# First weight parts rounded ahead of the norm, layer tables prepared ahead, and another order of the first loads

## The chip, the cores and the metric

The kernel runs on one core of a Trainium2 chip. The metric is the device time of one execution in microseconds; the number to forecast is the median over several runs. A profiled execution gives the trace from which the rows below are read.

## The reference, cut to what matters

Two blocks of two layers each, on 256 tokens of width 1024, all in float32. In the first block each layer is:

```
mod = silu(c) @ ada_w[l] + ada_b[l]              # six vectors of 1024
h = rmsnorm(x, norm1_g[l]) * (1 + sc1) + sh1
x = x + g1 * token_mix(h, positions, w_in[l], ...)   # proj = h @ w_in, a recurrence, attention with rotary
h = rmsnorm(x, norm2_g[l]) * (1 + sc2) + sh2
x = x + g2 * grouped_moe(h, w_router, ...)           # 16 experts, 2 chosen per token
```

The lower bounds of the recurrence's gate are a softmax over the two layers of `hg_lb_logits`. The second block (a recurrent layer, an attention layer, each with an MLP) is not touched by the change.

## The kernel before, in words

Activations lie transposed, 128 partitions by 8 tiles of 256 tokens (`x_t`, `h_t`). Weights stream through a ring of six slots of 2 MB (`ring`); SP issues every load in program order on one queue, each behind a wait for the last use of its slot. TensorE, ScalarE and VectorE each run one long program, and semaphores with named steps (`P0`, `A0`, `V0` in the prologue; `PE`, `AC`, `DV` in the layers) order them.

*Weights of w_in* are multiplied as a sum of three products of rounded numbers. A part is 128 columns (`W_PARTS`; parts 0 to 3 are unit 0, the columns of f). ScalarE rounds it (`round_part`, step `hi{n}`, L1579) into one of four places in slot 5; VectorE subtracts the rounded part from the original, in place (`rest_of_part`, step `lo{n}`, L2111). The activation h is split likewise, in two halves of four tiles: `h hi0`, `h hi1` on ScalarE (L1587), `h lo0`, `h lo1` on VectorE (L2123). The first part has its own order of products (`first_tile`, L999, L1002, L1006): 8 products hi by hi, 8 lo by hi, 8 hi by lo; the other parts (L896 to L898) take the three in turn for each tile.

*Prologue.* SP issues five small loads (columns, constants, router, router bias, positions; L730 to L735), all on the semaphore `loaded`, then four units of the modulation weights of layer 0 with x behind the first of them (L747, L749). Every engine waits for all five small loads before it does anything with inputs. ScalarE: silu(c), square of x, sine of the angles, a table load and the exponent for the lower bounds, the root for the first norm, a copy of the condition rows. VectorE: the conditions spread into a buffer, the position angles (L2023 to L2043), the lower bounds (L2048 to L2068), then a wait for the columns. TensorE: a condition row for units 0 and 1 (L943), the norm's sum of squares (L958), rows 2 and 3, then the rows turned into columns (L950). VectorE reduces these (L2017), adds the bias (L2074) and enters the loop over the two layers.

*Start of a layer.* VectorE copies the layer's tables `lp`, `lbl`, the modulation, and refills two condition buffers (L2098 to L2103), waits for the root (step `next norm`), and makes h in two halves: a product with the root for four tiles (L2081), then four scale-and-shift instructions (L2084). Then come `lo0`, `h lo0`, `h lo1`, `lo1`. ScalarE rounds `h hi0`, `h hi1`, then parts 0 to 3. At the end of layer 0, ScalarE squares x (L1714), TensorE sums the squares (L1282), and ScalarE takes the root for the next layer; the weights of layer 1 are issued once the expert rows are back (L767).

The wait that stands ahead of the first product:

```
pe.wait_ge(AC.sem, AC.at("hi0", l))
pe.wait_ge(AC.sem, AC.at("h hi1", l))
```

Of the kernel before, what the change touches and what calls it, by code (L numbers as in the profile page):

```python
# [23 lines left out]
P = 128  # L24
# [299 lines left out]
def act_steps():  # L324
    s = ["h hi0", "h hi1", "hi0", "hi1", "hi2", "hi3"]
# [23 lines left out]
def dve_steps():  # L349
    s = ["h1 0", "h1 1", "lo0", "h lo0", "h lo1", "lo1"] + low("f1") + low("q0") + ["fk"] + low("q1") + low("v1")  # L350
# [134 lines left out]
def program(nc, xT, positions, cols, consts, ext, w):  # L485

    pe1, act1, dve1 = pe_jobs(), act_steps(), dve_steps()
    with ExitStack() as ctx:
# [166 lines left out]

        loaded = sem("inputs_loaded")
# [15 lines left out]
        DV = Steps(sem("dve_done"), dve1)  # L672
        MA = Turns(sem("moe_act_done"), MOE_ACT, 0)
# [55 lines left out]
        def _(sp):  # L729
            sp.dma_start(par[:, :], cols).then_inc(loaded, 16)  # L730
            sp.dma_start(con[:, :], consts).then_inc(loaded, 16)
            sp.dma_start(wr, w["w_router"].rearrange("(k p) n -> p k n", p=P)).then_inc(loaded, 16)
            sp.dma_start(rbias, w["router_bias"].rearrange("(a n) -> a n", a=1).to_broadcast([P, NE]))\
                .then_inc(loaded, 16)
            sp.dma_start(posi[:, :], positions.to_broadcast([P, T])).then_inc(loaded, 16)  # L735
# [10 lines left out]
            for u in range(EARLY):  # L746
                sp.dma_start(flat_slot(u, SLOT), unit_rows(ada[0], D * 512 * u, SLOT)).then_inc(ring_full[u % SLOTS], 16)  # L747
                if u == 0:
                    sp.dma_start(x_t, xT).then_inc(x_loaded, 16)  # L749
            for l in range(2):  # L750
# [168 lines left out]
        def _(pe):  # L919
# [18 lines left out]
            pe.wait_ge(loaded, 16 * 5)  # L938
# [15 lines left out]
            for u in range(EARLY):  # L954
                if u == 2:
                    pe.wait_ge(A0.sem, A0.at("sq"))
                    for k in range(KT):
                        ins = pe.matmul(banks[6][:, 0:T], ones, h_t[:, k, :], start=(k == 0), stop=(k == KT - 1))  # L958
                    ins.then_inc(P0.sem, P0.one("norm"))
                pe.wait_ge(ring_full[u % SLOTS], 16 * (u // SLOTS + 1))  # L960
                condition_row(u, slot(u, KT, 512), EARLY, cond_now, LATE - 1).then_inc(P0.sem, P0.one(f"row{u}"))
            pe.wait_ge(A0.sem, A0.at("rows"))
            to_columns(banks[5], first_rows).then_inc(P0.sem, P0.one("columns"))
            for l in range(2):
# [44 lines left out]
                def split_tiles(name):  # L1009

                    b = job(name)
                    for i, n in enumerate(parts_of(name)):
# [3 lines left out]
                        pe.wait_ge(DV.sem, DV.at(f"lo{n}", l))  # L1016
# [523 lines left out]
        def _(act):  # L1540
            act.wait_ge(V0.sem, V0.at("zeros"))
            act.wait_ge(loaded, 16 * 5)
# [11 lines left out]
            act.activation(first_rows, banks[7][:, :], ACT.Copy).then_inc(A0.sem, A0.one("rows"))  # L1554

# [7 lines left out]
            for l in range(2):  # L1563
                def emptied(name, out, func, rows=P, width=512, **kw):
# [6 lines left out]
                    for n in parts_behind(name):  # L1571
                        round_part(n)

                def round_part(n):

                    u = W_PARTS[n][1]
                    s = AT[u] % MIX_SLOTS
                    act.wait_ge(ring_full[s], l * (16 * PER_LAYER[s]) + 16 * ((s < EARLY) + AT[u] // MIX_SLOTS + 1))
                    act.activation(w_hi(n), w_unit(n, ring), ACT.Copy).then_inc(AC.sem, AC.one(f"hi{n}"))  # L1579
# [8 lines left out]
                for n in range(PARTS):  # L1588
                    round_part(n)
# [7 lines left out]
                def fill(name):  # L1597
# [5 lines left out]
                    elif name == "kr":  # L1603
# [4 lines left out]
                        for n in parts_behind(name):  # L1608
                            round_part(n)
# [387 lines left out]
        def _(dve):  # L1997
# [8 lines left out]
            dve.wait_ge(loaded, 16 * 5)  # L2006
# [14 lines left out]

            ang, n = mix[:, 2 * T:3 * T], mix[:, 3 * T:4 * T]
# [54 lines left out]
            def modulated(src, gain_scale, shift, r, V, names):  # L2077

                for i, name in enumerate(names):
                    half = slice(4 * i, 4 * i + 4)  # L2080
                    tt(h_t[:, half, :], src[:, half, :], heads(r, 4), ALU.mult)  # L2081
                    dve.drain()
# [13 lines left out]
            for l in range(2):  # L2096
                bank = lambda name: bank_of[name]
                nc.vector.tensor_copy(lp[:, :], par[:, bass.ds(l * LP, LP)])  # L2098
                nc.vector.tensor_copy(lbl[:, :], lbs[:, bass.ds(l * (2 * HH), 2 * HH)])
                nc.vector.tensor_copy(mod[:, 0:2 * KT], modn[:, 0:2 * KT])  # L2100
                condition(cond_now, LATE - 1, cact[:, 0:KT])
                condition(cond_next, AU - 1, cact[:, bass.ds(l * KT, KT)])
# [5 lines left out]
                def rest_of_part(n):  # L2108

                    dve.wait_ge(AC.sem, AC.at(f"hi{n}", l))  # L2110
                    tt(w_unit(n, ring_lo), w_unit(n, ring), as_f32(w_hi(n)), ALU.subtract)\  # L2111
                        .then_inc(DV.sem, DV.one(f"lo{n}"))

                def rest_of(job):

                    for n in parts_of(job):
                        rest_of_part(n)

                rest_of_part(0)
# [5 lines left out]
                rest_of_part(1)  # L2125
# [462 lines left out]
```

## Time and profile before

| | |
|---|---|
| median of 3 runs | 2008.97 us (2007.92 to 2010.44) |
| profiled execution, its own time | 2012.4 us |
| its span in the trace | 2010.8 us |
| mean granted TensorE clock | 0.957 of full speed |
| TensorE busy | 1846.0 us, 92% |
| VectorE busy | 675.8 us, 34% |
| ScalarE busy | 591.5 us, 29% |

Busy time is a share of the whole span. Each stage has limits of its own, so what a change in one stage does is read from the order of time in that stage, from which wait ends last there. The profiled execution is one run; its own time is 1.6 us more than its span.

### The profile page before, as it was taken

The numbers are of one execution on the slowest core, as the hardware profiler recorded it, in microseconds if no ns is written. First come the engines' busy times: TensorE is split into PE (matmuls) and PEld (weight loads), VectorE is DVE, ScalarE is ACT, GpSimd is POOL, SyncE is SP. The second block draws the span as 40 slices with busy tenths as digits, with TensorE's granted clock in tenths as the row PEclk, the third lists the DMA queues.
The fourth block names the chain that finished last, engine by engine and source line by source line (L and its number), as shares of the span: only waits on it lengthen the run. The fifth ranks groups of instructions, "written<-read, shape, count | busy, mean of one in ns | idle before, by whom it ended". The sixth has DMA issues, their size and how long they took to land.

```text
span 2010.8 us, 26693 instructions
## 1 busy us (share of the span) xinstructions
PE 1846.0 (92%) x11077; PEld 1309.6 (65%) x11080; DVE 675.8 (34%) x1189; ACT 591.5 (29%) x988; POOL 66.9 (3%) x136
## 2 busy tenths in 40 slices
PE   4999996989995999997999995999899999898998
PEld 2888685323333888684333334766699988588998
DVE  4583413000003583513000004313355551516554
ACT  2335311111113325311111112141254423525443
POOL 0000001100001000001101000000000000000000
PEclk8999997999997999997999997999899999998999
DMA  9669653999976665753999947879944553133540
GB/s 391 256 265 394 269 241 120 421 428 427 428 308 232 252 256 226 299 228 145 427 428 427 412 173 282 340 312 428 384 185 167 182 194 120 69 126 129 195 178 21
DMA packets 52732, 541.04 MB, mean 269 GB/s; under 512 B 6817, under 2 KB 11169, under 8 KB 21665
## 3 DMA queue, kind: packets, MB, share of 16 engines
q1 hardware_dynamic: 42656, 505.66, 62.4%
q0 software_dynamic: 9984, 34.09, 4.6%
q8 instruction: 67, 1.10, 0.2%
q14 instruction: 25, 0.20, 0.0%
HBM read 589.53 MB, written 29.62 MB: 308 GB/s over the span
## 4 chain that ended last, share of the span: by engine, by line
PE 82%; DMA 8%; DVE 6%; ACT 2%; DVEq 1%; issue 1%; SPq 0%; POOL 0%; POOLq 0%; ACTq 0%; PEldq 0%
PE bank L933 15%; PE bank L1230 14%; PE bank L896 9%; PE bank L897 9%; PE bank L898 9%; PE bank L1254 6%; DMA ring<-in_w_up 5%; PE bank L943 3%; PE bank L1060 1%; PE bank L1338 1%; PE bank L1426 1%; DMA ring<-in_ada 1%; PE bank L1359 1%; DMA ring<-in_lru_w_out 1%; PE bank L1208 1%
## 5 line engine op out<-in xcount | busy, mean ns | idle before, releaser
L896 PE MATMUL bank<-split_x,split_w 128*128 128x256 f32 x1024 | 292.3, 285 | 1.1 <-DVE split_w L2401 1.1
L897 PE MATMUL bank<-split_x,split_w 128*128 128x256 f32 x1024 | 291.9, 285 | 0.0
L898 PE MATMUL bank<-split_x,split_w 128*128 128x256 f32 x1024 | 291.8, 285 | 0.0
L896 PEld LDWEIGHTS bank<-split_x,split_w 128*128 128x128 f32 x1024 | 198.9, 194 | 2.9 <-DVE split_w L2401 2.9
L897 PEld LDWEIGHTS bank<-split_x,split_w 128*128 128x128 f32 x1024 | 198.9, 194 | 0.0
L898 PEld LDWEIGHTS bank<-split_x,split_w 128*128 128x128 f32 x1024 | 198.8, 194 | 0.0
L2283 DVE TENSOR_TENSOR hidden<-cqkv,bank 128x256 f32<-128x256 f32 x46 | 19.4, 421 | 523.7 <-ACT cqkv L1681 523.7
L2401 DVE TENSOR_TENSOR split_w<-ring,split_w 128x1024 fp32r<-128x1024 f32 x128 | 156.3, 1225 | 94.7 <-ACT split_w L1794 94.7
L933 PE MATMUL bank<-h_t,ring 128*128 128x256 f32 x736 | 164.5, 385 | 11.9 <-DVE h_t L2084 8.1
L933 PEld LDWEIGHTS bank<-h_t,ring 128*128 128x128 f32 x736 | 141.2, 193 | 35.9 <-DVE h_t L2084 9.3
L1794 ACT ACTIVATE split_w<-ring 128x1024 fp32r<-128x1024 f32 x128 | 133.8, 1049 | 94.4 <-PE bank L898 91.4
L896 PE MATMUL bank<-hx_hi,ring_lo 128*128 128x256 f32 (+1 forms) x528 | 151.8, 287 | 0.0
L897 PE MATMUL bank<-hx_lo,ring_lo 128*128 128x256 f32 (+1 forms) x528 | 149.2, 283 | 0.0
L898 PE MATMUL bank<-hx_hi,ring_lo 128*128 128x256 f32 (+1 forms) x528 | 149.2, 282 | 0.0
L1230 PE MATMUL bank<-ring,h_t 128*64 128x512 f32 x576 | 130.1, 596 | 7.6 <-DMA ring<-in_w_up 5.2
L943 PE MATMUL bank<-ring,hidden 128*32 128x512 f32 x832 | 100.8, 625 | 18.8 <-DMA ring<-in_ada 18.8
L2111 DVE TENSOR_TENSOR ring_lo<-ring,ring_lo 128x1024 fp32r<-128x1024 f32 x76 | 88.2, 1200 | 86.2 <-ACT ring_lo L1579 86.2
L1254 PE MATMUL bank<-ring,mix 128*64 128x512 f32 x512 | 115.9, 594 | 1.2 <-ACT mix L1686 1.2
L1230 PE MATMUL bank<-mix,h_t 128*64 128x512 f32 x448 | 103.3, 604 | 3.8 <-DMA mix<-in_w_up 3.8
L1230 PE MATMUL bank<-ring,cqkv 128*64 128x512 f32 x448 | 103.3, 604 | 3.4 <-DMA ring<-in_w_up 3.4
L896 PEld LDWEIGHTS bank<-hx_hi,ring_lo 128*128 128x128 f32 (+1 forms) x528 | 99.8, 189 | 0.8 <-issue 0.5
L897 PEld LDWEIGHTS bank<-hx_lo,ring_lo 128*128 128x128 f32 (+1 forms) x528 | 99.9, 189 | 0.6 <-issue 0.5
(351 smaller groups left out, 2322.9 us busy)
## 6 DMA issues: line engine op xcount, KB each, us to landing
ring<-in_ada SPq DMA_DIRECT2D x48, 2048.0 KB, 12.2
ring<-in_w_down SPq DMA_DIRECT2D x32, 2048.0 KB, 16.6
ring<-in_w_gate SPq DMA_DIRECT2D x32, 2048.0 KB, 13.1
ring<-in_w_up SPq DMA_DIRECT2D x32, 2048.0 KB, 18.3
ring<-in_mlp_w SPq DMA_DIRECT2D x32, 2048.0 KB, 7.7
ring<-in_w_in SPq DMA_DIRECT2D x16, 2048.0 KB, 11.9
mix<-in_w_gate SPq DMA_DIRECT2D x14, 2048.0 KB, 15.6
mix<-in_w_up SPq DMA_DIRECT2D x14, 2048.0 KB, 20.1
```

The lines of the kernel that those rows point to most:

```text
L896: pe.matmul(out, hi, x_hi, start=start, stop=False, **kw)
L897: pe.matmul(out, hi, x_lo, start=False, stop=False, **kw)
L898: return pe.matmul(out, lo, x_hi, start=False, stop=stop, **kw)
L933: ins = pe.matmul(bank[0:width, place * T:place * T + T], w_ap[:, k, c0:c0 + width], rhs[:, k, :], start=(k == 0), stop=(k == nk - 1))
L943: ins = pe.matmul(banks[7][g:g + 32, :], cond[:, k, at - j:at - j + 32], unit[:, k, :], start=(j == 0 and k < 4), stop=(j == n - 1 and k > ...
L1060: ins = pe.matmul(b[:, P * h:P * h + P], ks[:, h, P * t:P * t + P], qs[:, h, P * t:P * t + P], start=True, stop=True)
L1208: ins = pe.transpose(banks[5 + k // 4][:, P * (k % 4):P * (k % 4) + P], raws[r % 3][:, P * k:P * k + P], ident)
L1230: ins = pe.matmul(banks[n % 2][CAP * g:CAP * g + CAP, :].rearrange("p (u c) -> p u c", u=2), xT[:, k, :], gu[:, :, k, 256 * g:256 * g + 25 ...
L1254: ins = pe.matmul(banks[2 + n % 2][CAP * g:CAP * g + CAP, :], hTs[n % 2][:, k % 2, CAP * (k // 2):CAP * (k // 2) + CAP], wd[:, k, 512 * g: ...
L1794: act.activation(part_hi(j), mlp_raw(slots, j), ACT.Copy)\
L2111: tt(w_unit(n, ring_lo), w_unit(n, ring), as_f32(w_hi(n)), ALU.subtract)\
L2401: tt(part_lo(j), mlp_raw(slots, j), as_f32(part_hi(j)), ALU.subtract)\
```

## The change

It has four parts.

1. The order of the first loads. Columns come first, on a semaphore of their own (`cols_loaded`); then modulation units 0 and 1, x, the constants, units 2 and 3; then positions, router and router bias. `loaded` now counts four loads. ScalarE's silu and VectorE's first conditions wait for the columns alone. TensorE waits for the four between row 1 and the norm, VectorE between the conditions and the angles.
2. Parts 0 and 1 are rounded ahead (`first_parts`): in layer 0 behind ScalarE's copy of the condition rows, for layer 1 behind the last square of x and ahead of the root. They have semaphores of their own, `FH` and `FL`. Their rests (`first_rests`) come in layer 0 ahead of VectorE's wait for the columns, in layer 1 ahead of its wait for the root.
3. In layer 0 the products of x with the root (`normed_half`) and the layer's tables (`prepare`) are done ahead of the wait for the columns.
4. `first_tile` starts its first four products when the first half of h is rounded, the next four when the second is.

The diff, cut to its core:

```diff
 SyncE
+            sp.dma_start(par[:, :], cols).then_inc(cols_loaded, 16)
...
+            for u in range(EARLY):
+                sp.dma_start(flat_slot(u, SLOT), unit_rows(ada[0], D * 512 * u, SLOT)).then_inc(ring_full[u % SLOTS], 16)
+                if u == 1:
+                    sp.dma_start(x_t, xT).then_inc(x_loaded, 16)
+                    sp.dma_start(con[:, :], consts).then_inc(loaded, 16)
+            sp.dma_start(posi[:, :], positions.to_broadcast([P, T])).then_inc(loaded, 16)
             sp.dma_start(wr, w["w_router"].rearrange("(k p) n -> p k n", p=P)).then_inc(loaded, 16)
             sp.dma_start(rbias, ...)\
                 .then_inc(loaded, 16)
-            sp.dma_start(posi[:, :], positions.to_broadcast([P, T])).then_inc(loaded, 16)
 TensorE
-            pe.wait_ge(loaded, 16 * 5)
             for u in range(EARLY):
                 if u == 2:
                     pe.wait_ge(A0.sem, A0.at("sq"))
+                    pe.wait_ge(loaded, 16 * 4)
...
                     hi, lo = w_hi(0), w_unit(0, ring_lo)
-                    pe.wait_ge(AC.sem, AC.at("hi0", l))
-                    pe.wait_ge(AC.sem, AC.at("h hi1", l))
+                    pe.wait_ge(FH.sem, FH.at("hi0", l))
                     for k in range(KT):
+                        if k % 4 == 0:
+                            pe.wait_ge(AC.sem, AC.at(f"h hi{k // 4}", l))
                         pe.matmul(bank[:, 0:T], hi[:, k, :], hx_hi[:, k, :], start=(k == 0), stop=False)
-                    pe.wait_ge(DV.sem, DV.at("lo0", l))
+                    pe.wait_ge(FL.sem, FL.at("lo0", l))
 ScalarE
-            act.wait_ge(loaded, 16 * 5)
+            act.wait_ge(cols_loaded, 16)
...
             act.activation(first_rows, banks[7][:, :], ACT.Copy).then_inc(A0.sem, A0.one("rows"))
+            def first_parts(l):
+                for n in range(2):
+                    round_part(n, l, FH)
+            first_parts(0)
...
-                for n in range(PARTS):
-                    round_part(n)
+                for n in range(2, PARTS):
+                    round_part(n, l)
...
                     act.activation(two(h_t, i), two(x_t, i), ACT.Square).then_inc(AC.sem, AC.one(SQ0[i]))
+                if l == 0:
+                    first_parts(1)
                 act.wait_ge(PE.sem, PE.at("next norm", l))
 VectorE
-            dve.wait_ge(loaded, 16 * 5)
+            dve.wait_ge(cols_loaded, 16)
...
             condition(cond_now, LATE - 1, cact[:, 0:KT]).then_inc(V0.sem, V0.one("condition"))
+            dve.wait_ge(loaded, 16 * 4)
...
+            def prepare(l):
+                dve.drain()
+                nc.vector.tensor_copy(lp[:, :], par[:, l * LP:l * LP + LP])
+                nc.vector.tensor_copy(lbl[:, :], lbs[:, l * (2 * HH):(l + 1) * (2 * HH)])
+                condition(cond_now, LATE - 1, cact[:, 0:KT])
+                condition(cond_next, AU - 1, cact[:, l * KT:(l + 1) * KT])
...
             dve.wait_ge(x_loaded, 16)
+            def normed_half(src, r, i):
+                half = slice(4 * i, 4 * i + 4)
+                tt(h_t[:, half, :], src[:, half, :], heads(r, 4), ALU.mult)
+            dve.wait_ge(AC.sem, AC.at("next norm", -1))
+            for i in range(2):
+                normed_half(x_t, rs[:, 0, :], i)
+            dve.wait_ge(P0.sem, P0.at(f"row{EARLY - 1}"))
+            prepare(0)
+            first_rests(0)
             dve.wait_ge(P0.sem, P0.at("columns"))
...
             for l in range(2):
                 bank = lambda name: bank_of[name]
+                if l:
+                    prepare(l)
                 nc.vector.tensor_copy(mod[:, 0:2 * KT], modn[:, 0:2 * KT])
+                dve.drain()
                 stt(amod[:, 0:KT], mod[:, KT:2 * KT], 1.0, lp[:, N1G:N1G + KT], ALU.add, ALU.mult)
                 dve.drain()
+                if l:
+                    first_rests(l)
                 dve.wait_ge(AC.sem, AC.at("next norm", l - 1))
-                modulated(x_t, amod[:, 0:KT], mod[:, 0:KT], rs[:, 0, :], DV, ["h1 0", "h1 1"])
+                modulated(x_t, amod[:, 0:KT], mod[:, 0:KT], rs[:, 0, :], DV, ["h1 0", "h1 1"], normed=(l == 0))
...
-                rest_of_part(0)
                 for i in range(2):
                     dve.wait_ge(AC.sem, AC.at(f"h hi{i}", l))
...
-                rest_of_part(1)
                 rest_of("f1")
```

## Rows read from the trace of the kernel before

**Rows 1.** The chain that ended last, share of the span by line, whole run.

```profile
PE bank L933 15%; PE bank L1230 14%; PE bank L896 9%; PE bank L897 9%; PE bank L898 9%; PE bank L1254 6%; DMA ring<-in_w_up 5%; PE bank L943 3%; PE bank L1060 1%; PE bank L1338 1%; PE bank L1426 1%; DMA ring<-in_ada 1%; PE bank L1359 1%; DMA ring<-in_lru_w_out 1%; PE bank L1208 1%
```

**Rows 2.** Order of time, SP's issues in the prologue (start, duration, issue).

```profile
1.00 0.40 SPq L730 DMA_DIRECT2D par<-in_cols  x1
...
4.60 2.05 SPq L747 DMA_DIRECT2D ring<-in_ada  x3
```

**Rows 3.** Order of time, TensorE, prologue (start, duration; idle before, releaser).

```profile
14.43 3.64 PE L943 MATMUL bank<-ring,hidden 128*32 128x512 f32 x16 [14.43 <-DMA ring<-in_ada]
21.70 3.49 PE L943 MATMUL bank<-ring,hidden 128*32 128x512 f32 x16 [3.64 <-DMA ring<-in_ada]
25.13 3.72 PE L958 MATMUL bank<-h_t,con 128*128 128x256 f32 x16
...
31.48 1.92 PE L943 MATMUL bank<-ring,hidden 128*32 128x512 f32 x16 [0.77 <-DMA ring<-in_ada]
...
44.43 2.07 PE L999 MATMUL bank<-hx_hi,ring_lo 128*128 128x256 f32 x8 [9.65 <-ACT ring_lo L1579]
...
49.32 0.28 PE L896 MATMUL bank<-hx_hi,ring_lo 128*128 128x256 f32 x1
```

**Rows 4.** Order of time, ScalarE, prologue.

```profile
9.49 1.28 ACT L1543 ACT_TABLE_LOAD   x1 [9.49 <-DMA posi<-in_positions]
...
19.59 1.28 ACT L1549 ACT_TABLE_LOAD   x1 [0.32 <-DVE lbs L2051]
20.89 0.21 ACT L1550 ACTIVATE lbs<-lbs 128x8 f32<-128x8 f32 x1
...
29.43 0.42 ACT L1531 ACTIVATE rs<-rs 128x256 f32<-128x256 f32 x1
33.47 0.60 ACT L1554 ACTIVATE mix<-bank 128x512 f32<-128x512 f32 x1 [3.62 <-PE bank L943]
...
42.37 1.06 ACT L1587 ACTIVATE hx_hi<-h_t 128x1024 fp32r<-128x1024 f32 x1 [1.54 <-DVE h_t L2084]
43.34 3.88 ACT L1579 ACTIVATE ring_lo<-ring 128x1024 fp32r<-128x1024 f32 x4
```

**Rows 5.** Transfers of the prologue: size and us from issue to landing.

```profile
par<-in_cols SPq DMA_DIRECT2D x1, 210.0 KB, 2.6
con<-in_consts SPq DMA_DIRECT2D x1, 964.0 KB, 4.9
```

**Rows 6.** Order of time, VectorE, prologue.

```profile
11.68 0.28 DVE L2023 CAST mix<-posi 128x256 f32<-128x256 int32 x1
...
22.48 0.24 DVE L2068 TENSOR_SCALAR lbs<-lbs 128x4 f32<-128x4 f32 x2
34.89 0.23 DVE L2017 TENSOR_REDUCE modn<-bank 128x16 f32<-128x64 f32 x1 [12.17 <-PE bank L950]
...
35.48 0.18 DVE L2098 COPY lp<-par 128x25 f32<-128x25 f32 x1
...
38.36 1.38 DVE L2084 TENSOR_SCALAR h_t<-h_t,amod,mod 128x256 f32<-128x256 f32 x4
...
44.41 1.23 DVE L2111 TENSOR_TENSOR ring_lo<-ring,ring_lo 128x1024 fp32r<-128x1024 f32 x1 [2.07 <-ACT ring_lo L1579]
```

**Rows 7.** Windows: span, busy time by engine, granted clock, DMA share, GB/s.

```profile
636.00:638.00 2.00, 2.00 (x6) 1.60 (x5) 1.83 (x8) 1.44 (x3) 0.00 (x0) 0.50 1.09 467
```

**Rows 8.** Order of time, start of the second layer, SP, VectorE and TensorE.

```profile
630.74 0.82 SPq L767 DMA_DIRECT2D ring<-in_w_in  x2
...
642.09 1.23 DVE L2081 TENSOR_TENSOR h_t<-x_t,rs 128x1024 f32<-128x1024 f32 x1 [3.42 <-ACT rs L1531]
...
635.45 5.61 PE L1282 MATMUL bank<-h_t,con 128*128 128x256 f32 x16 [0.35 <-ACT h_t L1714]
...
654.12 0.38 PE L896 MATMUL bank<-hx_hi,ring_lo 128*128 128x256 f32 x1
```

**Rows 9.** The first weight load of the second layer, us from issue to landing.

```profile
ring<-in_w_in SPq DMA_DIRECT2D x1, 2048.0 KB, 8.4
```

More of the change, by code:

```diff
@@ L324, in act_steps @@
 def act_steps():
-    s = ["h hi0", "h hi1", "hi0", "hi1", "hi2", "hi3"]
+    s = ["h hi0", "h hi1", "hi2", "hi3"]
     def emptied(*jobs):
@@ L349, in dve_steps @@
 def dve_steps():
-    s = ["h1 0", "h1 1", "lo0", "h lo0", "h lo1", "lo1"] + low("f1") + low("q0") + ["fk"] + low("q1") + low("v1")
+    s = ["h1 0", "h1 1", "h lo0", "h lo1"] + low("f1") + low("q0") + ["fk"] + low("q1") + low("v1")
     s += ["qk L1"] + low(FILL[0]) + ["diag t0", "diag t1"]
@@ L653, in as_f32 @@
             return ap.bitcast(F32)
+        cols_loaded = sem("columns_loaded")
         loaded = sem("inputs_loaded")
@@ L672, in program @@
         DV = Steps(sem("dve_done"), dve1)
+        FH = Turns(sem("first_parts_rounded"), ["hi0", "hi1"], 0)
+        FL = Turns(sem("first_parts_rest_done"), ["lo0", "lo1"], 0)
         MA = Turns(sem("moe_act_done"), MOE_ACT, 0)
@@ L1015, in split_tiles @@
                             continue
-                        pe.wait_ge(DV.sem, DV.at(f"lo{n}", l))
+                        who = FL if n < 2 else DV
+                        pe.wait_ge(who.sem, who.at(f"lo{n}", l))
                         hi, lo = w_hi(n), w_unit(n, ring_lo)
@@ L1554, in _, with round_part @@
             act.activation(first_rows, banks[7][:, :], ACT.Copy).then_inc(A0.sem, A0.one("rows"))
+            def round_part(n, l, A=AC):
+                u = W_PARTS[n][1]
+                s = AT[u] % MIX_SLOTS
+                act.wait_ge(ring_full[s], l * (16 * PER_LAYER[s]) + 16 * ((s < EARLY) + AT[u] // MIX_SLOTS + 1))
+                act.activation(w_hi(n), w_unit(n, ring), ACT.Copy).then_inc(A.sem, A.one(f"hi{n}"))
+            def first_parts(l):
+                for n in range(2):
+                    round_part(n, l, FH)
+            first_parts(0)
             def round_stream(A, V, turn=0):
@@ L1571, in emptied @@
                     for n in parts_behind(name):
-                        round_part(n)
[L1574 to L1579, printed above, removed]
+                        round_part(n, l)
                 def two(t, i, n=2):
@@ L2069, in _, with rest_of_part, first_rests @@
                    ALU.mult, ALU.add)
-            dve.wait_ge(x_loaded, 16)
+            def prepare(l):
[4 more added lines that the diff above has]
+                condition(cond_next, AU - 1, cact[:, l * KT:(l + 1) * KT])
+            def rest_of_part(n, l, V=DV):
+                who = FH if n < 2 else AC
+                dve.wait_ge(who.sem, who.at(f"hi{n}", l))
+                tt(w_unit(n, ring_lo), w_unit(n, ring), as_f32(w_hi(n)), ALU.subtract).then_inc(V.sem, V.one(f"lo{n}"))
+            def first_rests(l):
+                for n in range(2):
+                    rest_of_part(n, l, FL)
+            dve.wait_ge(x_loaded, 16)
+            def normed_half(src, r, i):
[7 more added lines that the diff above has]
+            first_rests(0)
             dve.wait_ge(P0.sem, P0.at("columns"))
@@ L2075, in _, with modulated @@
             dve.drain().then_inc(V0.sem, V0.one("mods"))
-            def modulated(src, gain_scale, shift, r, V, names):
+            def modulated(src, gain_scale, shift, r, V, names, normed=False):
                 for i, name in enumerate(names):
-                    half = slice(4 * i, 4 * i + 4)
-                    tt(h_t[:, half, :], src[:, half, :], heads(r, 4), ALU.mult)
-                    dve.drain()
+                    if not normed:
+                        normed_half(src, r, i)
+                        dve.drain()
                     for k in range(4 * i, 4 * i + 4):
@@ L2097, in _ @@
                 bank = lambda name: bank_of[name]
-                nc.vector.tensor_copy(lp[:, :], par[:, bass.ds(l * LP, LP)])
-                nc.vector.tensor_copy(lbl[:, :], lbs[:, bass.ds(l * (2 * HH), 2 * HH)])
+                if l:
+                    prepare(l)
                 nc.vector.tensor_copy(mod[:, 0:2 * KT], modn[:, 0:2 * KT])
-                condition(cond_now, LATE - 1, cact[:, 0:KT])
-                condition(cond_next, AU - 1, cact[:, bass.ds(l * KT, KT)])
+                dve.drain()
                 stt(amod[:, 0:KT], mod[:, KT:2 * KT], 1.0, lp[:, N1G:N1G + KT], ALU.add, ALU.mult)
                 dve.drain()
+                if l:
+                    first_rests(l)
                 dve.wait_ge(AC.sem, AC.at("next norm", l - 1))
-                modulated(x_t, amod[:, 0:KT], mod[:, 0:KT], rs[:, 0, :], DV, ["h1 0", "h1 1"])
[L2108 to L2112, printed above, removed]
+                modulated(x_t, amod[:, 0:KT], mod[:, 0:KT], rs[:, 0, :], DV, ["h1 0", "h1 1"], normed=(l == 0))
                 def rest_of(job):
                     for n in parts_of(job):
-                        rest_of_part(n)
-                rest_of_part(0)
+                        rest_of_part(n, l)
                 for i in range(2):
```

13 lines of the change are left out of this document (5 added, 8 removed).

## The prediction

> **What bounds the kernel now.** I began with the chain of work that ended last: matrix multiplications hold most of it, and the only transfers in it worth a name are the expert weights and the first modulation units [rows 1]. The change edits two short stretches, the prologue and the start of the second layer, so I then read the order of time there, engine by engine. In the prologue SP has issued every first load by 6.65 us (the last three from 4.60 on, in 2.05, [rows 2]), yet TensorE starts its four condition rows only as the modulation units land, the second at 21.70 and the fourth at 31.48 [rows 3]. The queue is what sets these times: between 14.43 and 21.70 x (1024 KB) and one unit (2048 KB) landed, 3.15 MB in 7.27 us or 433 GB/s, and the next two units took 9.78 us, 429 GB/s. They land in the order of issue and without gaps. From the last row on, a single file of work leads through ScalarE, TensorE and VectorE to the first weight product at 44.43 and, after its 24 matrix products, to the second part at 49.32; from there TensorE runs without a wait. So 49.32 is the number to recompute. The table of positions, the last of the five small loads, had landed at 9.49 [rows 4]; this freed everything that waits on the small loads, 22 us before the last unit.
>
> **The change, part by part.** *Order of loads.* Columns stay first (landed 1.00 + 2.6 = 3.60 us, [rows 2, 5]), then come two units, x, the constants, two units, and only then positions, router and router bias. The same ten loads run through the same queue, so its end does not move: the last of them lands where the fourth unit landed, near 31.5. In between, a unit takes 4.9 us (9.78 / 2). From 3.60 to 9.49 the constants (964 KB [rows 5], 2.3 us at 430 GB/s) and the three small loads took 5.9 us, so the three small ones cost up to 3.6 us of queue, and the fourth unit now lands near 27.9. What matters is who waits for them. The count of four (constants, positions, router, bias) is awaited by TensorE before the norm's products, with rows 2 and 3 queued behind that wait, and by VectorE before the position angles, with everything it does up to the first modulated half queued behind. Call the moment L. Taken: 31.5. Bounds: 27.9 if the small loads cost nothing at the end of the queue; 34.1 if the last one adds the 2.6 us that the columns needed from issue to landing on an empty queue. The nearer row is the before's own end of queue, so I take that. By the Trainium skill, page "DMA: Bandwidth & Descriptors", section Specifications, one core gets about 358 GB/s from HBM; the 10.84 MB of these loads would then take 30.3 us instead of the 25.2 us at 430 GB/s. This case's 429 to 433 GB/s disagrees with it, and the sum above doesn't use it.
>
> *What follows L on VectorE.* Before, the angles began at 11.68 and the lower-bound tables, with ScalarE's table load of 1.28 us between, were done at 22.48 + 0.24 = 22.72 [rows 4, 6]: 11.04 us, all of it hidden under the landing of the units. After, it starts at L and that cover is gone. Then, in the new order of the code:
> two normed halves, 2 x 1.2 (1.23 each, [rows 8]): L + 13.4;
> layer tables, copy of the modulation and gain, 1.6 (from 35.48 to 38.36 are 2.88 us, less one normed half with its drain, 1.30, [rows 6]): L + 15.0;
> the two rests of weight parts, 2 x 1.2 (1.23, [rows 6]): L + 17.4;
> reduction of the columns and bias, 0.6 (34.89 to 35.48): L + 18.0;
> two modulated halves, 1.38 + 1.3 ([rows 6], no drain between them): L + 20.8;
> ScalarE rounds the second half, 1.06 [rows 4]: L + 21.9;
> TensorE has done four of the 24 products on the first half by then; the other 20 at the before's pace (4.89 us for 24, 44.43 to 49.32, [rows 3]) take 4.1: L + 26.0.
> With L = 31.5 the second part starts at 57.5, against 49.32: **+8.2 us**.
>
> The other engines do not set this. ScalarE ends the lower-bound exponent at L + 9.4 (21.10 less 11.68), the norm's root about 1 us later, L + 10.4, before VectorE asks for it at L + 11.0. TensorE, idle since about 17, comes to the norm cold: the second layer's norm took 5.61 us [rows 8], where the granted clock was 0.50 [rows 7], against 3.72 in the prologue [rows 3]. That gives L + 5.6, and rows 2 and 3 at 1.92 each L + 9.4, at half the pace L + 13; VectorE's tables, which wait for row 3, start at L + 13.4. So even the low clock costs nothing here. ScalarE copies the rows (0.60), then rounds parts 0 and 1 (0.97 each, [rows 4]) by L + 13 or, with the low clock, L + 15.6; their rests start at L + 14.7 and could lose about 1 us in that case. The first w_in unit, issued after row 0 (about 12 us), lands one unit behind the queue's end, 36.4, ahead of ScalarE's need at L + 11. Moving the two roundings and rests ahead of the norm is thus worth little here: VectorE does the rests, the normed halves and the tables after L all the same, only in another order. What it takes from ScalarE's path is one rounding (about 1 us), and starting on four products early 0.8 us, both inside the sum.
>
> *Second layer.* The wait of the first product falls from rounding h and then part 0 to rounding h alone. The weights were issued at 630.74 and landed 8.4 us later [rows 8, 9], 639.1; two roundings end at 641.1. The norm's products end at 635.45 + 5.61 = 641.06, so the root starts on time. The rests of both parts follow part 0's rounding, 640.2, by 2.4: VectorE is free at 642.6, and the normed half, which began at 642.09, starts 0.5 us late. What is saved: one rounding between the second half of h and the first product (in the prologue 43.43 to 44.43, 1.0, [rows 3, 4]) and four of the 24 products, 0.8 of 4.89; less the 0.5, the second part starts at 652.8 instead of 654.12: **-1.3 us**. Bounds: 0, if the weights land a microsecond later and push the root; -1.9, if the half microsecond is not lost and TensorE's clock rises sooner thanks to the early four.
>
> The semaphores split off change no instruction, and the tables of the second layer are copied where they were, ahead of the 3.42 us in which VectorE idles for the root [rows 8]. The sum is +8.2 - 1.3 = **+6.9 us**. The profiled execution took 2012.4 us, 1.6 of it outside its span and 3.4 above the median; the difference is put on the median: 2008.97 + 6.9 = 2015.9.
>
> **Rivals.** *The small loads overtake (not slower).* Positions, router and bias, issued by about 7 us, could slip past the big loads and land with the constants: 3.6 + 4.9 + 4.9 + 2.4 + 2.3 = 18.1. Then L + 11 = 29.1, normed halves 31.5, tables 32.9; now the first w_in unit binds (36.4), rounding to 37.4, rests 39.8, columns, gain and modulated halves 43.5, rounding and 20 products 48.7. That is 0.6 before 49.32, and with the second layer -1.9 in all: 2007.1, no change. It decides from L below 24.6, where L + 26.0 - 49.32 is 1.3. The Trainium skill speaks for it in that page's section "Queues, rings and completion order": completion is not first in, first out per issuing engine, though each DMA engine takes its descriptors in ring order. Against it: x and the units landed in the order of issue, to within the rate of the queue [rows 3]. 0.08.
>
> *The delay is absorbed downstream (no change).* If a later stage were paced by transfers begun early, the 6.9 us would be found again: expert weights have 5% of the chain [rows 1]. Against it: each of those loads is issued on a wait for TensorE's or VectorE's progress in the same layer, so they start later by as much. About -1 to +2: 2009.5. 0.08.
>
> *The small loads are cheap and the second layer gains fully.* L = 27.9 and -1.9: +2.7, 2011.7. It shares the mechanism and is the lower end of the likeliest case.
>
> **How the numbers follow.** The likeliest case has 0.82, and by its bounds runs from +2.7 to +10.8 (8.2 + 2.6); the two others hold 0.16 near 2007 and 2009.5, 0.02 I can't place. The range 2010.0 to 2019.5 holds nearly all of the first and leaves out most of the others. This kernel can be told from no change at about 0.2%, 4.0 us. Slower by more: 0.82 less the 0.03 under +4, 0.79, rounded to 0.80. Within: 0.08 + 0.06 of the two rivals, with the lower end of the first, 0.16. Faster by more: 0.04, for it takes -4 where the largest gain that I can add up is -1.9 plus 0.6.
>
> **What would show it.** Right: TensorE idle from about 17 to 31 with a wait on a transfer of router, bias or positions ahead of the norm; VectorE's angles at about 31.5 instead of 11.68; first products near 52, the second part near 57.5; second layer's first tile one microsecond or so shorter. Wrong: angles before 24; or the same delay at 57.5 and a stage later on that gives it back; or a second layer that starts later because the roundings hold up the root.

## The result, and the profile after

| | before | after |
|---|---|---|
| median | 2008.97 us | 2020.66 us (5 runs, 2014.19 to 2021.68) |
| ratio after to before | | 1.0047, 95% interval 1.0029 to 1.0066 |
| profiled execution, its span | 2010.8 us | 2019.9 us |
| mean granted TensorE clock | 0.957 | 0.953 |
| first layer, start of the second weight part | 49.32 us | 57.70 us |

The change makes the kernel slower, by the ratio 9.4 us (5.8 to 13.3). The two medians lie 11.7 us apart, and the one after lies above 2019.5, the upper end of the range forecast; by the ratio, which takes in every run, the time after is 2018.4, inside it. The prologue accounts for 8.4 us. The second layer's part gains 1 us where it stands; in this execution the stretch behind it gives more than that back.

SP's issues in the profile after, answering [rows 2] (start, duration, issue):

```profile
1.00 0.40 SPq L733 DMA_DIRECT2D par<-in_cols  x1
...
4.46 0.46 SPq L749 DMA_DIRECT2D posi<-in_positions  x1
4.95 0.46 SPq L750 DMA_DIRECT2D w_router<-in_w_router  x1
5.45 20.37 SPq L751 DMA_DIRECT2D router_bias<-in_router_bias  x1
25.86 0.91 SPq L770 DMA_DIRECT2D ring<-in_w_in  x2
```

Three of the four awaited loads have been issued by 5.41; the issue of the fourth occupies SP for 20.37 us, and w_in waits behind it. TensorE in the same stretch, answering [rows 3]:

```profile
9.22 3.64 PE L945 MATMUL bank<-ring,hidden 128*32 128x512 f32 x16 [9.22 <-DMA ring<-in_ada]
14.03 1.92 PE L945 MATMUL bank<-ring,hidden 128*32 128x512 f32 x16 [1.17 <-DMA ring<-in_ada]
31.56 6.47 PE L961 MATMUL bank<-h_t,con 128*128 128x256 f32 x16 [15.61 <-DMA router_bias<-in_router_bias]
37.97 3.64 PE L945 MATMUL bank<-ring,hidden 128*32 128x512 f32 x32
42.33 0.66 PE L952 MATMUL bank<-con,mix 128*128 128x128 f32 x4 [0.72 <-ACT mix L1559]
...
57.70 0.28 PE L899 MATMUL bank<-hx_hi,ring_lo 128*128 128x256 f32 x1
```

The first two rows come 5 to 8 us earlier than before. This lead is spent in an idle time of 15.61 us ahead of the norm, put down to the router bias. VectorE, answering [rows 6]:

```profile
31.45 0.29 DVE L2038 CAST mix<-posi 128x256 f32<-128x256 int32 x1 [25.44 <-DMA router_bias<-in_router_bias]
...
42.41 2.35 DVE L2108 TENSOR_TENSOR h_t<-x_t,rs 128x1024 f32<-128x1024 f32 x2
44.84 0.18 DVE L2088 COPY lp<-par 128x25 f32<-128x25 f32 x1
```

VectorE's angles begin at 31.45 instead of 11.68, and up to the normed halves it waits for nothing but ScalarE's exponent (1.56 us). ScalarE, answering [rows 4]:

```profile
42.17 2.00 ACT L1566 ACTIVATE ring_lo<-ring 128x1024 fp32r<-128x1024 f32 x2
50.87 1.06 ACT L1599 ACTIVATE hx_hi<-h_t 128x1024 fp32r<-128x1024 f32 x1 [6.70 <-DVE h_t L2129]
```

The weight parts are rounded ahead, and then ScalarE idles 6.70 us for VectorE's h. The start of the second layer, TensorE, answering [rows 8]:

```profile
655.04 1.19 PE L1003 MATMUL bank<-hx_hi,ring_lo 128*128 128x256 f32 x4 [5.16 <-ACT hx_hi L1599]
657.54 1.22 PE L1003 MATMUL bank<-hx_hi,ring_lo 128*128 128x256 f32 x4 [1.31 <-ACT hx_hi L1599]
658.56 1.91 PE L1006 MATMUL bank<-hx_hi,ring_lo 128*128 128x256 f32 x8
660.27 1.81 PE L1010 MATMUL bank<-hx_lo,ring_lo 128*128 128x256 f32 x8
661.92 0.29 PE L899 MATMUL bank<-hx_hi,ring_lo 128*128 128x256 f32 x1
```

The first square of x on ScalarE, after and before, and the last eight products of the first tile before:

```profile
643.53 0.63 ACT L1726 ACTIVATE h_t<-x_t 128x512 f32<-128x512 f32 x1 [3.01 <-DVE x_t L2332]
...
634.77 0.63 ACT L1714 ACTIVATE h_t<-x_t 128x512 f32<-128x512 f32 x1 [3.01 <-DVE x_t L2294]
653.02 1.10 PE L1006 MATMUL bank<-hx_lo,ring_lo 128*128 128x256 f32 x8
```

From the first square to the second part are 18.39 us against 19.35 before: 0.96 gained. The early four products are there, but the whole tile now runs at the low clock (granted clock 0.51 between 655 and 662): the last eight take 1.81, 1.10 before.

### The profile page after: what moved, and what is told of

The parts are those of the page before. It is cut to its first block, busy times and chain, and to the rows that moved or that the text cites. A ratio compares the mean times of both kernels' runs of the same rounds, so it can differ in the third digit from the quotient of the medians.

```text
span 2019.9 us, 26698 instructions
## 1 busy us (share of the span) xinstructions
PE 1851.9 (92%) x11080; PEld 1312.7 (65%) x11080; DVE 675.7 (33%) x1189; ACT 591.1 (29%) x988; POOL 66.7 (3%) x136
## 4 chain that ended last, share of the span: by engine, by line
PE 81%; DMA 8%; DVE 6%; ACT 1%; DVEq 1%; issue 1%; SPq 0%; POOL 0%; POOLq 0%; ACTq 0%; PEldq 0%
PE bank L936 15%; PE bank L1235 14%; PE bank L899 9%; PE bank L900 9%; PE bank L901 9%; PE bank L1259 6%; DMA ring<-in_w_up 5%; PE bank L945 3%; PE bank L1065 1%; PE bank L1431 1%; PE bank L1343 1%; DMA router_bias<-in_router_bias 1%; PE bank L1364 1%; DMA ring<-in_lru_w_out 1%; PE bank L1213 1%
## 5 line engine op out<-in xcount | busy, mean ns | idle before, releaser
L945 PE MATMUL bank<-ring,hidden 128*32 128x512 f32 x832 | 102.3, 633 | 10.4 <-DMA ring<-in_ada 10.4
```

The lines of the kernel that those rows point to most:

```text
L945: ins = pe.matmul(banks[7][g:g + 32, :], cond[:, k, at - j:at - j + 32], unit[:, k, :], start=(j == 0 and k < 4), stop=(j == n - 1 and k > ...
```

## The experiments

Throughout, "the second part" is the start of the second weight part in the first layer, 49.32 before and 57.70 after. A ratio is to the kernel before on the same chip, whose median was 2009.4 to 2010.1 there (2012.8 beside the single executions of e3a and e3b).

**e1: the small loads first again, the rest as changed**

```diff
             sp.dma_start(par[:, :], cols).then_inc(cols_loaded, 16)
+            sp.dma_start(con[:, :], consts).then_inc(loaded, 16)
+            sp.dma_start(wr, ...).then_inc(loaded, 16)
+            sp.dma_start(rbias, ...).then_inc(loaded, 16)
+            sp.dma_start(posi[:, :], ...).then_inc(loaded, 16)
...
-                if u == 1:
+                if u == 0:
                     sp.dma_start(x_t, xT).then_inc(x_loaded, 16)
```

> The changed kernel with the five small loads first again and x behind the first unit; all the rest as changed. Theory (the order of loads costs it, since the last small load frees TensorE and VectorE only at 31.45): the angles begin near 9.5, and the second weight part is then set by the first w_in unit, which lands near 36.3 and whose rests stand ahead of the columns on VectorE: rounding 37.4, rests 39.8, modulated halves 43.5, second part near 49.1 against 49.32 before; second layer shorter by 0.8 to 1.0; total -0.5 to -1.5 us against before. Rival (roundings, rests and tables ahead of the norm cost time themselves): second part stays near 53 or later, total +3 or more.

Median 2012.09 us, ratio 1.0004 (0.9989 to 1.0018), +0.8 us (-2.2 to +3.6). The angles are back at 9.41, the second part at 49.67. The fourth condition row started at 32.27 in this execution, 31.48 before, so from there to the second part 0.4 us is gained. The loss in the prologue goes with the order of the loads; the rest of the change brings no gain that the total shows.

**e2: the kernel before with the new order of loads and its waits alone**

```diff
-            dve.wait_ge(loaded, 16 * 5)
+            dve.wait_ge(cols_loaded, 16)
...
+            dve.wait_ge(loaded, 16 * 4)
             ang, n = mix[:, 2 * T:3 * T], mix[:, 3 * T:4 * T]
```

(SP's order and the waits of ScalarE and TensorE are likewise those of the change.)

> The kernel before with the new order of the first loads and the waits that go with it, and nothing else of the change. Theory (order): the last small load lands near 31.4, VectorE's angles start there, the columns are reduced near 43.1 and the second part starts 14.4 us later, 57.5; no gain in the second layer; total +8 us, as much as the whole change or up to 1 us more. Rival (rounding ahead costs): second part near 50 to 52, total +1 to +3. Second rival (the changed kernel loses the rest to a lower granted clock in later stages, not by its own doing): the total differs from the sum of the stages by -1 to +4 us from run to run, here as there.

Median 2020.0, ratio 1.0044 (1.0029 to 1.0059): +8.8 us, as much as the second part moved, 49.32 to 58.18. Order of time of e2, VectorE:

```profile
31.85 0.29 DVE L2025 CAST mix<-posi 128x256 f32<-128x256 int32 x1 [25.87 <-DMA router_bias<-in_router_bias]
```

It is the same wait, with none of the rounding moved. Between 58.18 here and 57.70 in the changed kernel lie 0.5 us, but 0.4 of them is the wait itself, which ended at 31.85 here and at 31.45 there. From the angles to the second part are 26.33 and 26.25 us: while this wait stands, the work moved ahead brings about 0.1 us in the first layer.

**e3a and e3b: which of the two waits.** In e3a TensorE waits for the constants alone, VectorE for all four loads. In e3b the positions are issued right behind the constants; VectorE waits for these two, TensorE for all four.

```diff
 e3a, TensorE
-                    pe.wait_ge(loaded, 16 * 4)
+                    pe.wait_ge(con_loaded, 16)
 e3b, VectorE
-            dve.wait_ge(loaded, 16 * 4)
+            dve.wait_ge(con_loaded, 16 * 2)
```

> The changed kernel, but TensorE waits in the prologue for the constants alone; VectorE still waits for all four. Prediction's claim (VectorE's angles and what follows them set the end, TensorE's wait costs nothing): row 3 ends near 32 instead of 41.6, and the second weight part stays at 57.5 within 0.5 us. Rival (TensorE's wait, its cold norm and rows 2 and 3 set it): second part 4 us or more earlier.

> The changed kernel with positions right behind the constants and VectorE waiting for these two alone; TensorE still waits for all. By the rows: angles near 21, norm's products from 31.6, row 3 done near 41.8, normed halves by 41.5, tables by 43, rests of the parts (rounded behind the copy of the rows) by 45.7, modulated halves by 49.4, second part near 55: 2.7 us earlier than in the changed kernel, so TensorE's wait alone still costs 5.7. Rival (VectorE's wait alone makes the loss): second part near 49.

One execution each: 2015.56 and 2018.28, beside 2012.8 for the kernel before. Order of time of e3a, TensorE:

```profile
19.22 3.69 PE L962 MATMUL bank<-h_t,con 128*128 128x256 f32 x16 [1.31 <-DMA con<-in_consts]
...
28.95 3.64 PE L946 MATMUL bank<-ring,hidden 128*32 128x512 f32 x16 [3.01 <-DMA ring<-in_ada]
42.29 1.11 PE L953 MATMUL bank<-con,mix 128*128 128x128 f32 x4 [9.69 <-ACT mix L1560]
```

The norm runs 12 us earlier and the fourth row is done at 32.6, yet the transposes come at 42.29, against 42.33 with the wait: ScalarE's copy of the rows stands behind the sine and the exponent, for which VectorE is late. The second part came at 56.65, 1.1 earlier (more than the 0.5 that the expectation allowed), since TensorE ran the first tile's later products at the high clock. In e3b the angles start at 21.00, but the norm still at 31.45; ScalarE rounds the weights at 42.23 and the second part comes at 54.74. So VectorE's wait sets the time, and TensorE's, hidden beside it, would alone still cost 5.4 us against before.

**e4: neither engine waits for the router.** Positions as in e3b, both engines wait for constants and positions, and TensorE waits for the other two ahead of the router's products.

```diff
-                    pe.wait_ge(loaded, 16 * 4)
+                    pe.wait_ge(con_loaded, 16 * 2)
...
+                pe.wait_ge(loaded, 16 * 2)
                 b = job("router")
```

> The changed kernel with positions right behind the constants, and TensorE and VectorE waiting in the prologue for these two alone; router and router bias still come last and are awaited ahead of the router. Theory (order): the angles begin near 20, row 3 ends near 32 with the fourth unit, and the rests of the first w_in unit (landing near 36) bind; second part near 49, second layer -0.9; total about -1 us against before. Rival (the queue itself, not the waits: big loads first delay what matters): second part stays above 55 and the total above +5.

Median 2010.73, ratio 0.9998 (0.9985 to 1.0011), second part 48.37. Angles at 20.79. Order of time of e4, VectorE:

```profile
37.29 2.36 DVE L2099 TENSOR_TENSOR ring_lo<-ring,ring_lo 128x1024 fp32r<-128x1024 f32 x2 [1.46 <-ACT ring_lo L1568]
39.57 0.22 DVE L2033 TENSOR_REDUCE modn<-bank 128x16 f32<-128x64 f32 x1
```

Now another link binds. The rests stand ahead of the columns in VectorE's order, and wait for ScalarE's rounding, which began at 36.20 when w_in had landed. The columns were ready at 35.72 (four transposes of 0.66 from 35.06) and are reduced only at 39.57.

**e5: e4, with the first layer's rests behind the modulated halves**

```diff
-            first_rests(0)
...
+                if l == 0:
+                    rest_of_part(0, l, FL)
                 for i in range(2):
                     dve.wait_ge(AC.sem, AC.at(f"h hi{i}", l))
```

> As the run without the wait on the router, and in the first layer the two rests stand behind the two modulated halves on VectorE, as before the change. Theory: the landing of the first w_in unit no longer holds the columns and the modulated halves; ScalarE has rounded both parts by 38.4, h is rounded near 40, 20 products follow, second part near 44.4, 4.9 us ahead of before, second layer -0.9; total -4 to -6 us. Rival (row 3 and ScalarE's copy, not the rests, bind): second part near 48 to 49, total -1 to -2.

Median 2007.78, ratio 0.9986 (0.9975 to 0.9996), -2.8 us, less than the 4 to 6 expected; second part 45.43. Order of time of e5, VectorE and ScalarE:

```profile
35.70 0.22 DVE L2033 TENSOR_REDUCE modn<-bank 128x16 f32<-128x64 f32 x1
...
36.77 2.67 DVE L2130 TENSOR_SCALAR h_t<-h_t,amod,mod 128x256 f32<-128x256 f32 x8
...
38.11 2.00 ACT L1568 ACTIVATE ring_lo<-ring 128x1024 fp32r<-128x1024 f32 x2 [4.62 <-DMA ring<-in_w_in]
```

The reduction is at 35.70, as soon as the columns are there; the rests ahead had put the landing of w_in in front of it. What binds here is w_in on ScalarE, a wait of 4.62 us that ends at 38.11. With the normed halves and the tables done ahead, the modulated halves end 3.74 us behind the start of the reduction, 7.45 before (34.89 to 42.34); that is about the whole lead over the kernel before. The rounding ahead stands in front of h on ScalarE, and no run separates what it brings alone.

**e7: the bias ahead of the router**

```diff
-            sp.dma_start(wr, ...).then_inc(loaded, 16)
             sp.dma_start(rbias, ...).then_inc(loaded, 16)
+            sp.dma_start(wr, ...).then_inc(loaded, 16)
```

> The changed kernel with the router bias issued ahead of the router. Theory (the router's small packets hold the load behind them): the bias is issued near 5 us without a hold and lands with the positions, the last awaited load is the router near 29.8 instead of 31.45, and the second part comes 1.6 us earlier, 56.1. Rival (the tenth load is held whichever it is): SP stands at the router until about 26 and the wait ends near 31 again, second part 57.5.

One execution, 2019.22; second part 58.05. Order of time of e7, SP:

```profile
5.02 0.45 SPq L750 DMA_DIRECT2D router_bias<-in_router_bias  x1
5.51 0.43 SPq L752 DMA_DIRECT2D w_router<-in_w_router  x1
13.11 13.45 SPq L770 DMA_DIRECT2D ring<-in_w_in  x2
```

The bias is issued at once now, and w_in behind the router is held (the first of its two issues takes 12.97 of the 13.45). But the norm still starts at 31.92, on the router. So the 20 us for which SP was held at the bias do not make the late moment; the end of the queue does. My expectation of an earlier start fell.

**e6 and e11: the second layer's part alone.** In e6 the order of the loads and of the first layer is as before (the columns keep a semaphore of their own), and only the second layer rounds ahead and starts its first tile early; VectorE copies the tables of both layers in the order of the change. In e11, besides, the first tile waits for both halves of h, so that nothing of it starts early.

```diff
 e6, against before
                     act.activation(two(h_t, i), two(x_t, i), ACT.Square).then_inc(AC.sem, AC.one(SQ0[i]))
+                if l == 0:
+                    first_parts(1)
...
+                if l:
+                    first_rests(l)
 e11, against e6
+                    pe.wait_ge(AC.sem, AC.at("h hi1", l))
                     for k in range(KT):
-                        if k % 4 == 0:
-                            pe.wait_ge(AC.sem, AC.at(f"h hi{k // 4}", l))
```

> Loads and first layer in the order of before; the rounding ahead and the first four products ahead in the second layer alone. By the profiles so far the second layer's part gives 0.9 to 1.0 us (18.4 instead of 19.35 from the first square of x to the second weight part). Theory (the rest of the measured times is the granted clock of later stages, which differs from run to run by chance): total -1.0, and the median within 2 us of that. Rival (the earlier start in the second layer costs clock later in that layer, as the fall in its up-projections in four profiles suggests): the fall shows here too and the total is +0.5 to +2.

> Loads and first layer as in the kernel before; in the second layer the two parts are rounded ahead of the root, but the first tile waits for both halves of h again before its first product. From the first square to the second part some 18.9 to 19.2 us, against 19.35 before and 18.35 with the early four products. Theory A 'the early four products, run at the low clock, are what brings the later fall': no fall in the second layer's up-projections, 2008.5 to 2009.5 in time, no difference from before. Theory B 'the rounding ahead, that is ScalarE's and VectorE's new order, or the mere shift brings it': the fall of 1.7 to 3.4 us in the up-projections is there, and the time is 2011.5 to 2013.5.

e6: median 2013.34, ratio 1.0017 (1.0008 to 1.0027), slower by 3.4 us (1.6 to 5.4), though its second layer gains 1 us from the first square to the second part. e11: median 2012.99, ratio 1.0004 (0.9992 to 1.0016), and 19.10 us for that stretch. The place where the profiles show time given back is the rotary products of the second layer's attention and the condition rows behind them. These have 32 rows or 32 columns of weights (`32*96` and `128*32`). The expectations call the stretch the up-projections, which stand just ahead of it. Order of time, TensorE, in the kernel before:

```profile
821.45 3.67 PE L1121 MATMUL bank<-mix,con 32*96 32x512 f32 x8
824.96 0.59 PE L1125 MATMUL bank<-krs,con 32*96 32x256 f32 x2
825.48 5.36 PE L943 MATMUL bank<-ring,hidden 128*32 128x512 f32 x48
```

the same in the kernel after:

```profile
829.17 3.89 PE L1126 MATMUL bank<-mix,con 32*96 32x512 f32 x8
832.86 1.05 PE L1130 MATMUL bank<-krs,con 32*96 32x256 f32 x2
833.84 8.06 PE L945 MATMUL bank<-ring,hidden 128*32 128x512 f32 x48
```

and the windows of the kernel after there (busy time of PE, PEld, DVE, ACT, POOL, granted clock, DMA share, GB/s):

```profile
822.00:828.00 6.00, 6.00 (x23) 3.30 (x22) 0.00 (x0) 2.21 (x4) 0.00 (x0) 1.00 0.52 224
834.00:840.00 6.00, 6.00 (x32) 1.34 (x32) 5.70 (x11) 0.00 (x0) 0.00 (x0) 0.56 0.59 194
```

TensorE is busy without a gap, and the granted clock falls from 1.00 (2.4 GHz) to 0.56, most of the window at the low level (1.2 GHz). The three groups together take 3.4 us longer. In e6 the 48 rows take 6.90, and e11:

```profile
827.90 7.59 PE L945 MATMUL bank<-ring,hidden 128*32 128x512 f32 x48
```

e11 has the fall without the early four products, so theory A falls as far as the profile goes. The time decides neither: the median lies in theory B's range, but the ratio is +0.8 us (-1.6 to +3.2), which leaves room for both.

**e8: the first layer of e5 alone, the second layer as before**

```diff
 against e5
-                if l == 0:
-                    first_parts(1)
...
-                if l:
-                    first_rests(l)
```

> As the run with the rests behind h, but the second layer as before the change. By stages: second weight part of the first layer near 45.4, 3.9 us ahead of before, nothing from the second layer: total -3.9. Theory (chance): median within 2 us of that and about 1 above the run with the rests behind h. Rival (the second layer's part costs later): median below that run's, total -4 to -6, and no fall of the clock in the second layer's up-projections.

Median 2005.89, ratio 0.9981 (0.9970 to 0.9993), -3.8 us; second part 44.8. The 48 rows of the second layer take 5.36. The total is the theory's, the full clock is the rival's.

**e9 and e10: router and bias behind w_in.** e9 is e5 with these two loads issued behind the first two units of w_in; e10 is the same with the second layer as before.

```diff
                     sp.dma_start(flat_slot(s, width), ...).then_inc(ring_full[s], 16)
+                    if l == 0 and u == 1:
+                        sp.dma_start(wr, ...).then_inc(loaded, 16)
+                        sp.dma_start(rbias, ...).then_inc(loaded, 16)
```

> As the run with the rests behind h, with router and router bias issued behind the first two w_in units. In the earlier runs SP stood at the issue of the router bias from 5.5 to 26 or 28 us, and the first w_in unit was issued only then, landing near 38. Theory (the router's many small packets hold what is issued behind them): w_in is issued at 13 when row 0 is done, lands near 35, ScalarE's roundings no longer hold h; second part near 44.6, total -5.5. Rival (the number of loads under way holds SP, whichever comes last): w_in is issued late again, second part stays at 45.4.

> First layer and loads as in the version with router and bias behind the first two units of w_in, second layer as in the kernel before. The second weight part of the first layer should start at 44.8 again, 4.5 us earlier than in the kernel before. Theory 'the second layer's part gains about 1 us in its own stage and gives back more later through the granted clock': without it the up-projections of the second layer run at full clock and the whole lead stays, so 2004.0 to 2005.0 against 2009 (-4 to -5). Rival 'the fall comes with any shift of the second layer's start': the fall of 1.7 to 3.4 us in these up-projections is in this kernel's profile too, and the time stays within -1 to -3.

e9: 2005.17, ratio 0.9976 (0.9965 to 0.9987), -4.8 us, second part 44.84. e10: 2004.66, ratio 0.9968 (0.9953 to 0.9983), -6.4 us (3.4 to 9.4): it beats both kernels. Order of time of e10, SP:

```profile
13.09 3.42 SPq L768 DMA_DIRECT2D ring<-in_w_in  x2
16.56 0.54 SPq L770 DMA_DIRECT2D w_router<-in_w_router  x1
17.14 19.46 SPq L771 DMA_DIRECT2D router_bias<-in_router_bias  x1
```

and TensorE:

```profile
21.42 6.25 PE L963 MATMUL bank<-h_t,con 128*128 128x256 f32 x16 [5.29 <-DMA posi<-in_positions]
...
39.66 2.42 PE L1005 MATMUL bank<-hx_hi,ring_lo 128*128 128x256 f32 x8 [5.23 <-ACT hx_hi L1602]
...
44.57 0.28 PE L901 MATMUL bank<-hx_hi,ring_lo 128*128 128x256 f32 x1
```

w_in is now issued at 13.09 instead of 25.86, SP is held behind it where nothing near waits for SP, and the second part starts at 44.57. The 48 rows of the second layer take 5.36 here.

## Why the prediction was right, and where a term was off

**The direction and the mechanism.** The forecast was +6.9 through one wait, and the measured +9.4 (5.8 to 13.3) has that wait as its cause: e2 brings 8.8 with it alone, and e4 and e5, which remove it, bring nothing or a gain.

**The moment L.** Taken 31.5, found 31.45. The reason given, the before's own end of queue, holds: e7 moves the last place to the router and gets 31.8. That SP would be held for 20 us on the way was not foreseen; it put the issue of w_in at 25.86 instead of near 12. Its first unit landed about 10.4 later, 36.3, where 36.4 was forecast, and ScalarE came for it at 42.17, so nothing hung on it here. It does in e5.

**VectorE's file after L.** Lower-bound tables done at 42.50, L + 11.05 (11.04 forecast); normed halves at L + 13.3 (13.4); second half of h rounded at 53.22, L + 21.8 (21.9); second part L + 26.25 (26.0). So +8.4 against +8.2.

**TensorE's wait at nothing.** Right while VectorE's wait stands (e3a: transposes 42.29 against 42.33), although the norm, at the low clock, took 6.47 against the 5.6 of the working. The cover is VectorE's lateness; without it the wait costs 5 to 6 us (second part 54.74 in e3b, 49.32 before, 48.37 in e4, which has neither wait).

**Rounding ahead is worth little.** Right: 26.25 us from L to the second part, 26.33 in e2 without it, so 0.1 us. What I had not seen: as soon as the wait is gone, the rests ahead of the columns cost 3 us (e4 to e5, 48.37 to 45.43).

**The delay isn't absorbed.** The distance of ScalarE's instructions to those of before is 8.4 us at 52 and 8.8 at 631. The rival of no change falls. So does the other one: the small loads did not overtake.

**The second layer, the term that was mis-sized.** "-1.3" stood for the whole of its effect. The stage itself gave -0.96. The rests pushed the first normed half back by 0.3 (7.59 us behind the first square, 7.32 before; 0.5 forecast), and the early four products came, but the last eight ran at the low clock, 1.81 against 1.10. In the total even its sign is in doubt: e6, with this part alone, measures +3.4 (1.6 to 5.4), e11, without the early four products, +0.8 (-1.6 to +3.2). Sum by stages of the profiled execution after: 8.4 less 1.0, plus 3.4 at the rotary products and condition rows, is 10.8 at that place, where the distance reads 11.1; at the end of the span it is 9.1. Of the 2 us in between, 1.1 go back where the kernel before ran at a granted clock of 0.72 in its profiled execution (1314 to 1320) and the kernel after at 1.00 (1325 to 1331).

**How far the cause of this is shown.** Ten kernels have the second layer's part (after, e1, e3a, e3b, e4, e5, e6, e7, e9, e11). In nine their profile shows the 48 condition rows of that layer at 6.54 to 8.06 us, in e3b at 5.36. Four don't have it (before, e2, e8, e10), all at 5.36; for e10 this was forecast. In time, e6 is slower than before, and e9 and e5 trail e10 and e8 by 1.6 and 1.0 us, the last two within their intervals. Against it: the same stretch of the first layer takes either duration in kernels whose first layers are alike (7.78 in e9, 5.36 in e10), and 7.64 in the kernel before, so a single profile proves little. The profiled executions of e9 and e11 are also the slowest of their twelve, and e8's the second fastest, so the profiles lie further apart than the medians. The Trainium skill, page "TensorE: Matmul & The Clock Gate", section "What's actually happening", says that the window in which the clock gate watches TensorE runs free and is not reset when a kernel starts; by that such a fall could come or not with a shift of the work. No run here separates that. The fall in e6's profile costs 1.6 us (6.90 less 5.36, and 0.1 at the product ahead). Its first layer came 0.9 late (second part 50.25), of which 0.1 was left at the second layer's first square (634.87); with the stage's -1.0 that is a sum of +0.7. The distance to the kernel before reads 1.05 behind the fall and 1.1 at the end of the span, both under the interval of the total, so as far as one profile shows, this fall doesn't account for the whole of what e6 lost. e11 shows the fall without the early four products, so these aren't its condition; its time settles nothing, and which step brings the fall stays open.

## What to carry to other kernels

A small load that many engines wait for belongs ahead of the large ones: 200 KB at the end of a queue of 10.8 MB cost 8.4 us because a serial file of work on another engine stood behind it. Where it has to come late, its wait belongs where it is first used: in e4 and e5 the router and its bias still come last, and the loss is gone. Before work is moved ahead of a wait, look at what the moved work itself waits for, and let nothing that hangs on a late transfer stand in front of something that is ready. A gain of one microsecond in a stage is to be confirmed in the total, for the stretch behind it can run at another clock.

## What was not expected of the hardware

SP was held at one load's issue for 20.37 us, where its neighbours took 0.46. In the kernels with the router late in the queue it is the load issued right behind the router's weights (64 KB) that is held: the bias (20.37 here, 19.46 in e10), or w_in (12.97 in e7). The hold ended 3.9 us before the router had landed in the kernel after (25.82 and 4.95 + 24.8) and 5.7 before in e7 (13.11 + 12.97 and 5.51 + 26.3). With the router third in an almost empty queue (e1) the bias behind it took 0.58. Why SP is held stays open: these runs show which load is held, and none varies the router's load itself.

The granted clock fell in a stretch in which TensorE was busy throughout, at products with 32 rows or columns of weights (0.56 between 834 and 840 in the kernel after, busy 6.00 of 6.00 us), and rose again behind it (1.00 between 840 and 846). The Trainium skill, page "TensorE: Matmul & The Clock Gate", section "HAM oscillation — how this bites in real kernels", ties such falls to gaps in which TensorE waits for transfers; this stretch had none.
